# Attention: output products in pairs behind two score tiles, and the last three together

## What was changed

Before, each tile's scores were followed by the output product of two tiles earlier, with a group of maxima on either side. Now the tiles from 3 on go in pairs: scores, maxima, scores, maxima, then two output products one behind the other, then a third group of maxima. In the last pair the ninth group of maxima and the transpose come ahead of the outputs 5 and 6, and the prompt's outputs and output 7 follow directly. The matmuls are the same in number and operands.

```diff
-                for kt in range(2, KT9):
-                    scores(i, s, kt)
-                    if after and 3 <= kt <= 7:
-                        max_scores(i, n, 2 * kt - 6)
-                    if kt == 7:
-                        prompt_scores(i, s)
-                    outputs(i, s, kt - 2)
-                    if kt == 8:
-                        prompt_outputs(i, s)
-                    if after:
-                        if 3 <= kt <= 6:
-                            max_scores(i, n, 2 * kt - 5)
-                        if kt == 7:
-                            max_rows_T(i, n)
+                scores(i, s, 2)
+                outputs(i, s, 0)
+                for kt in (3, 5, 7):
+                    t = 3 * (kt // 2) - 3
+                    for m in range(2):
+                        scores(i, s, kt + m)
+                        if kt + m == 7:
+                            prompt_scores(i, s)
+                        if after:
+                            max_scores(i, n, t + m)
+                    if after and kt == 7:
+                        max_scores(i, n, t + 2)
+                        max_rows_T(i, n)
+                    for m in range(2):
+                        outputs(i, s, kt - 2 + m)
+                    if after and kt < 7:
+                        max_scores(i, n, t + 2)
+                prompt_outputs(i, s)
                 outputs(i, s, KT9 - 2)
```

## The program it belongs to

```python
q = (cq @ w_uq).reshape(B, L, N_HEADS_B, QK_DIM)
...
kv = (keys_c @ w_ukv).reshape(B, Lk, N_HEADS_B, NOPE_DIM + V_DIM)
k = jnp.concatenate([kv[..., :NOPE_DIM], keys_r ...], axis=-1)
v = kv[..., NOPE_DIM:]
...
s = jnp.einsum('bqhd,bkhd->bhqk', qi, k).astype(jnp.float32) * ATTN_SCALE
p = jax.nn.softmax(s, axis=-1)
return jnp.einsum('bhqk,bkhd->bqhd', p.astype(v.dtype), v)
```

## The kernel as it stood

| What | us |
|---|---|
| Time, median of three (lowest to highest) | 1377.63 (1376.91 to 1379.94) |
| Profiled execution: time, span | 1377.77, 1376.0 |
| TensorE matmuls busy in the span | 1310.8 (95%) |
| VectorE, ScalarE, GpSimd busy in the span | 694.3, 409.5, 217.2 |
| Six score matmuls of a tile, 776.66 to 778.06 | 1.40 |
| A group of maxima ahead of an output product, 774.35 to 774.97 | 0.62 |
| First and second reduction of a group | 0.94, 0.54 |
| The ninth group's matmul, start to the next start, 753.52 to 753.68 | 0.16 |

### Its profile

How to read it: one execution, slowest core, us unless ns; L and a number is a source line. 1 busy time by engine, 2 the same in 40 slices (tenths; PEclk the granted TensorE clock), 3 DMA queues, 4 the chain that set the end, 5 groups by cost and what they waited for, 6 DMA issues and landing times.

```text
span 1376.0 us, 17405 instructions
## 1 busy us (share of the span) xinstructions
PE 1310.8 (95%) x6680; PEld 1028.6 (75%) x6680; DVE 694.3 (50%) x998; ACT 409.5 (30%) x726; POOL 217.2 (16%) x164
## 2 busy tenths in 40 slices
PE   6698999999999998979999999999999999999997
PEld 2697999999994345655555555568889999999886
DVE  4712222323134379676888777864523233334743
ACT  2812112121112212234444444624442111112221
POOL 1411100000001300005554455700000000000000
PEclk8699999999999999989999999999999999999999
DMA  8311233333233002240000000022211111112511
GB/s 363 134 55 35 85 118 121 128 111 138 98 150 121 11 31 99 70 145 6 7 24 6 23 0 0 20 96 92 77 73 51 32 48 32 32 33 90 216 46 62
DMA packets 30159, 105.95 MB, mean 77 GB/s; under 512 B 3707, under 2 KB 7999, under 8 KB 26784
## 3 DMA queue, kind: packets, MB, share of 16 engines
q1 hardware_dynamic: 28384, 98.25, 20.0%
q10 hardware_dynamic: 1728, 7.08, 1.3%
HBM read 88.61 MB, written 16.66 MB: 77 GB/s over the span
## 4 chain that ended last, share of the span: by engine, by line
PE 81%; DVE 10%; issue 3%; DMA 3%; POOL 1%; ACT 1%; SPq 0%; DVEq 0%; PEld 0%; POOLq 0%; ACTq 0%; PEldq 0%
PE bank L554 43%; PE bank L1014 14%; PE bank L883 6%; PE bank L908 4%; PE bank L776 2%; DVE amax_part L1799 2%; DMA SCR<-x_sample_in 2%; PE bank L864 2%; PE bank L1086 2%; PE bank L565 1%; PE bank L842 1%; DVE amax_part L1801 1%; PE bank L719 1%; POOL ssq L2059 1%; PE bank L919 1%
## 5 line engine op out<-in xcount | busy, mean ns | idle before, releaser
L554 PE MATMUL bank<-H_r,WR_r 128*128 128x384 f32 x1728 | 353.0, 336 | 1.4 <-DVE H_r L1977 1.2
L554 PEld LDWEIGHTS bank<-H_r,WR_r 128*128 128x128 f32 x1728 | 302.7, 188 | 6.2 <-issue 4.2
L554 PE MATMUL bank<-H_r,SCR_r 128*128 128x384 f32 x480 | 161.1, 336 | 0.0
L2113 POOL TENSOR_TENSOR fw<-fw,SCR 128x1024 f32<-128x1024 f32 x54 | 131.2, 2430 | 65.5 <-ACT SCR L1423 64.8
L1423 ACT ACTIVATE SCR<-bank 128x512 f32<-128x512 f32 x144 | 83.4, 598 | 107.3 <-PE bank L883 80.1
L2059 POOL TENSOR_SCALAR ssq<-ssq 128x1 f32<-128x1 f32 (+1 forms) x35 | 15.8, 453 | 552.9 <-ACT bank L1149 453.3
L554 PE MATMUL bank<-H_r,WX_r 128*128 128x384 f32 x384 | 99.9, 341 | 3.3 <-PEq L653 3.3
L1603 DVE SCALAR_TENSOR_TENSOR SCR<-bank,col,SCR 128x766 f32<-128x766 f32 (+1 forms) x96 | 43.0, 510 | 107.7 <-ACT SCR L1302 106.3
L554 PEld LDWEIGHTS bank<-H_r,SCR_r 128*128 128x128 f32 x480 | 90.5, 189 | 0.0
L1014 PE MATMUL bank<-KV_r 128*128 128x512 f32 x256 | 80.9, 392 | 0.0
L908 PE MATMUL bank<-SCR 128*64 128x512 f32 x288 | 78.7, 616 | 0.0
(11 more groups left out here) (324 smaller groups left out, 2171.5 us busy)
## 6 DMA issues: line engine op xcount, KB each, us to landing
WR<-w_mod_in SPq DMA_DIRECT2D x16, 1024.0 KB, 6.9
SCR<-w_in_in SPq DMA_DIRECT2D x20, 512.0 KB, 3.4
H<-w_mod_in SPq DMA_DIRECT2D x4, 2048.0 KB, 14.3
SCR<-x_sample_in SPq DMA_DIRECT2D x16, 512.0 KB, 14.4
WR<-w_io_in SPq DMA_DIRECT2D x16, 512.0 KB, 3.4
sp_rows<-SCR SPq DMA_DIRECT2D x9, 512.0 KB, 2.6
KV<-sp_rows SPq DMA_DIRECT2D x9, 512.0 KB, 7.8
H<-w_oe_in SPq DMA_DIRECT2D x2, 2048.0 KB, 12.6
```

What stands on the lines that cost most here:

```text
L554: last = nc.tensor.matmul(out, l, r, start=(n == 0), stop=(n == len(pairs) - 1))
L2113: ptt(p_acc, pT[0] if kt == 1 else p_acc, pT[kt % 3], ALU.add).then_inc(p_added, 1)
```

## A guess before measuring

TensorE was taken to bound attention, busy 34.31 of a head's 35.00 us at full clock. Seven heads at 2.4 - 0.7 - 0.9 gave +5.6 us, the eighth gained 0.9: net +4.7, so 1382.3 us, range 1376 to 1388.

## On the chip

Slower: a run takes 0.75% more time than it did.

The changed kernel takes 1389.03 us (median, 1387.51 to 1390.49) against 1377.33 us of the kernel before in the same comparison: ratio 1.0075, 95% interval 1.0063 to 1.0087, slower by 8.7 to 12.0 us (the medians lie 11.7 us apart, the spans of the profiled executions 10.6).

A forecast was written before the change was run, and what follows sets the result against it.

The forecast's parts named there:

- The wait: End of a head's maxima, groups 7 to 9 and transpose: TensorE stands about 2.4 us, outputs 5 to 7 queued behind.
- The gain of a block: Output products standing alone in attention: about 0.3 us per block; seven blocks a head become four, giving back 0.9 us.
- the strongest way to the other side: Weight load behind each type change: 0.6 us saved per block, 24 blocks save 14 us, 1375 us; chance of faster 0.12.
- old waits: TensorE's idle time in attention before, 0.69 us a head: looser spacing of the maxima should remove most of it.
- the +0.8 of the forecast: Each of seven heads gaining maxima for the next: 2.4 - 0.7 - 0.9; over the seven, +5.6 us.
- The eighth head: Last head of attention, preparing no maxima for a next one: it only gains, 0.9 us.
- All three parts that the forecast counted: Cost of a lone output block: about 0.1 us on entry, 0.1 on leaving, 0.1 for the slow first matmul.
- the change of number type: Between plain output matmuls and rounded maxima matmuls: next start after four outputs takes 1.01 us instead of 0.91.
- The 0.1 us on entry and 0.1 on leaving: Either side of a lone output block: about 0.1 us each, two parts of the 0.3 us per block.
- the slow first matmul behind a block: Group of maxima behind an output block: starts slowly, about 0.1 us of the 0.3 us per block.

## Review

### Why the prediction was right in direction and wrong in its sum

The forecast was 4.7 us slower, at 1382.3 us; measured were about 10 us (8.7 to 12.0). The time of 1389.03 us lies 1 us above the end of the stated range, 1388.

**The wait was right in mechanism and size.** It was foretold that the last three groups of maxima, now issued with no output product between them, would run into VectorE, which first reduces the seventh group, then splits a query part (1.4 to 1.6 us), and only then reduces the eighth, whose bank the ninth needs; TensorE was to stand about 2.4 us a head. It stands 1.78 + 0.59 = 2.37 us.

**The gain of a block was sized too small.** The forecast put 0.3 us on each output product that no longer stands alone, 0.9 us a head for three. With the joined end kept and the pairs undone, which makes two blocks more, a head takes 1.0 us longer when its waits are taken off, so a block is worth about 0.5 us. That is nearer to the 0.6 us that the forecast named as the strongest way to the other side. The sum for a head at full clock is then -1.5 (blocks) - 0.8 (old waits, 5.6 us in seven heads) + 2.4 (new waits) = +0.1 us, not the +0.8 of the forecast. Undisturbed heads measure +0.2: 37.24 us against 37.07. The eighth head, priced at a gain of 0.9 us, gained 0.05: between the row sums on either side it takes 25.28 us instead of 25.33. A likely reason, not tested by itself, is that no maxima stand between two score tiles there. The second tile starts 0.39 and 0.59 us after the start of the first's last score matmul (890.06 to 890.45 and 895.21 to 895.80 in the kernel after), where score matmuls in a row take 0.23; for the longer of the two the trace names ScalarE's exponentials.

**The clock was not in the sum at all, and it is the main cause.** The forecast priced the wait as idle time only. In four of its seven occurrences TensorE's granted clock fell from 1.00 to 0.50, to 1.2 GHz, during or just behind it, and the outputs that come next ran at half speed for 3 to 7 us: heads of 38.8 to 40.1 us. When the two waits were kept as long as they are and only filled with matmuls that nobody reads, the clock stayed at 1.00, every full head took about 37.25 us and the kernel 1379.47 us, 1.4 us over the kernel before (1378.04 us in that comparison). Attention went from 295.61 to 287.00 us; the kernel before takes 285.22. So 8.6 us of the 10.4 us that attention lost are the fall of the clock, and less than 2 us are the rest: at full clock the change is a loss of 1 to 2 us, close to none. The Trainium skill, in "TensorE: Matmul & The Clock Gate", section "What's actually happening", tells of the same two levels and that activity releases the lower one. The rows agree on the levels: slices in which the clock does not change have 0.50 or 1.00.

The two errors have opposite signs. With heads as they are at full clock and the fall of the clock still left out, the sum comes to 7 x 0.17 - 0.05 = +1.1 us, about 1379 us, near no change. That the forecast stood clearly on the slower side is thus in part luck: the gain that it sized too small made up for some of the cost of the clock that it left out.

**Which half of the change does it.** With only the last three together the kernel took 1395.3 us; with only the pairs 1377.03 us, 0.1% under the kernel before; with both 1389.03 us. The joined end is the harmful part, and the pairs pay for some of it. The other possibility was that an output product delayed by a tile holds up the exponentials, whose buffers it releases. In the seven heads with maxima the trace of the kernel after lists no wait of TensorE for an exponential; in the eighth it lists one, of 0.2 us.

**Why the end had no cover.** Before, a score tile of 1.40 us stood between the eighth and the ninth group (788.86 to 790.26), and the prompt's scores and an output product between the ninth group and the transpose (790.74 to 792.18); TensorE then waited 0.73 us at most ahead of the ninth group, and not ahead of the transpose. In the new order nothing stands in either place. VectorE isn't behind when the end begins: in one head of the kernel after, TensorE issues the eighth group at 795.50, and VectorE, done with the seventh, starts the query split at 795.58; the split and the first reduction of the eighth take until 797.92. Nor is the spacing of the earlier groups the reason, though the first eight now start 2.17 us apart on average (780.34 to 795.50) instead of 1.97 (774.35 to 788.12): with the first six groups in their old order and only the end joined, TensorE stands 1.7 and 0.59 us, as with the whole change; with those six in the new order and a score tile again between the eighth group and the ninth, 0.52 and 0.59.

**What the gain of a block is made of.** It can be read off two stretches without waits. Before, a group of maxima, an output product and a group take 2.32 us (782.21 to 784.53). In the kernel after, a group, a pair of output products and a group take 3.11 us (782.29 to 785.40), and a group between score matmuls 0.53 (780.34 to 780.87). So two single products with four groups cost 4.64 us, one pair with four groups 3.11 + 2 x 0.53 = 4.17: 0.47 us less. All three parts that the forecast counted are there: one group fewer ahead of an output (0.62 against 0.53), the way out of the outputs (two times 1.01 against 1.86), and the slow start of a group behind them (twice 0.69 against 0.63 and 0.53).

On the way in and out, where the forecast named the change of number type, rows point to the tile's shape: a group of maxima takes 0.53 us ahead of 128-column matmuls, be they of the rounded type (780.34 to 780.87 in the kernel after) or of the plain one (753.31 to 753.84 in the kernel with filled waits), and 0.62 ahead of the 64-column outputs; and outputs followed by plain 128-column matmuls take 1.00 us (803.88 to 804.88 in the kernel after, same type), followed by 64-column ones 0.91. The Trainium skill says in "TensorEngine Tiling (Array Packing)", section "Key Properties", that a change of tiling mode drains the engine. The 0.1 us on entry and 0.1 on leaving agree with that, but no run here shows the drain itself. For the slow first matmul behind a block the type isn't ruled out: the first rounded score matmul behind plain matmuls of 128 columns takes 0.53 us to the next start (770.06 to 770.59 in the kernel before), the others 0.23.

### What to carry to other kernels

Joining products of one shape saves their changeovers, here 0.5 us each where the score tiles had other work between them and next to nothing where they had none. But what stood between them was also the cover for another engine's chain: before joining, count what that engine still has to do when the last piece is issued. A wait on TensorE is priced twice, as idle time and as what the clock may take from the work behind it. Where a short wait can't be avoided, matmuls that nobody reads can be worth more than the idle time they fill: here they brought back about 9 us.

### What the runs showed of the hardware that was not expected

Waits of 1.8 and 0.6 us, or 1.7 and 0.6, were followed by a fall of the clock to 0.50 in four of seven cases, in one traced execution of each of two kernels; waits of 0.52 and 0.59 us in one of seven; the same places filled with matmuls in none. A single wait of 1.96 us ahead of the first head was followed by no fall in any of the five traces. Equal waits had unequal results within one execution: heads of 37.24 and 40.10 us follow each other with waits of 1.78 and 1.79 us. What decides between them was not tried.
